# Seven block products for the up product, and a down product summed in PSUM

**Profile.** One profiled execution on the slowest core, in us unless ns is written; L12 is line 12 of the kernel. 1 busy time (PEld: TensorE's weight loads), 2 busy tenths in 40 slices (PEclk: granted clock), 3 DMA queues, 4 the chain that ended last, 5 costly groups with the idle time before them and its releaser, 6 DMA issues.

```text
span 1465.4 us, 20742 instructions
## 1 busy us (share of the span) xinstructions
PE 1431.7 (98%) x8521; PEld 1302.1 (89%) x8521; DVE 712.6 (49%) x1199; ACT 465.7 (32%) x689; POOL 74.3 (5%) x127
## 2 busy tenths in 40 slices
PE   7999999989999999999999999999999999999996
PEld 7999988956677889999999999999999999999895
DVE  6415443177786545535353535344444435353528
ACT  6324434066576434221221212121212121212123
POOL 3000003021000020000000000000000000000001
PEclk9999999999999999999999999999999999999998
DMA  7121113135414233111111111111111111111107
GB/s 248 60 59 58 51 61 113 62 105 177 140 45 144 87 92 125 58 29 58 29 57 29 57 29 57 29 56 29 47 39 36 50 29 57 29 57 29 43 1 178
DMA packets 80813, 100.32 MB, mean 68 GB/s; under 512 B 4474, under 2 KB 64667, under 8 KB 80614
## 3 DMA queue, kind: packets, MB, share of 16 engines
q1 hardware_dynamic: 71608, 67.73, 15.4%
q0 software_dynamic: 9152, 31.84, 6.9%
HBM read 82.93 MB, written 16.62 MB: 68 GB/s over the span
## 4 chain that ended last, share of the span: by engine, by line
PE 95%; DVE 3%; ACT 1%; issue 1%; DMA 0%; SPq 0%; DVEq 0%; ACTq 0%
PE PS L1576 51%; PE PS L1944 19%; PE PS L1912 6%; PE PS L1677 5%; PE PS L1565 5%; PE PS L1752 3%; PE PS L1827 2%; PE PS L1600 2%; PE PS L1683 1%; PE PS L1869 1%; DVE f_acc L1514 1%; PE PS L1842 1%; DVE f_acc L1542 1%; PE PS L1775 1%; DMA gains<-in_norm_g 0%
## 5 line engine op out<-in xcount | busy, mean ns | idle before, releaser
L1576 PE MATMUL PS<-act_hi,w_hi 128*128 128x384 f32 x1152 | 208.7, 335 | 0.0
L1576 PE MATMUL PS<-act_hi,w_lo 128*128 128x384 f32 x1152 | 207.9, 334 | 0.0
L1576 PE MATMUL PS<-act_lo,w_hi 128*128 128x384 f32 x1152 | 207.9, 334 | 0.0
L1576 PEld LDWEIGHTS PS<-act_hi,w_hi 128*128 128x128 f32 x1152 | 200.6, 188 | 0.9
L1576 PEld LDWEIGHTS PS<-act_hi,w_lo 128*128 128x128 f32 x1152 | 200.4, 188 | 0.0
L1576 PEld LDWEIGHTS PS<-act_lo,w_hi 128*128 128x128 f32 x1152 | 200.4, 188 | 0.0
L1514 DVE TENSOR_TENSOR f_acc<-f_acc,PS 128x512 f32<-128x512 f32 x216 | 145.3, 686 | 76.8 <-PE PS L1944 76.8
L1944 PE MATMUL PS<-w_hi,f_lo 128*128 128x512 f32 x432 | 168.3, 390 | 0.0
L1944 PE MATMUL PS<-w_lo,f_hi 128*128 128x512 f32 x432 | 168.3, 389 | 0.0
L1944 PE MATMUL PS<-w_hi,f_hi 128*128 128x512 f32 x432 | 168.2, 389 | 0.0
L1035 ACT ACTIVATE w_hi<-raw 128x1024 fp32r<-128x1024 f32 x72 | 72.1, 1048 | 225.5 <-PE PS L1944 219.5
(11 more groups left out here) (349 smaller groups left out, 1893.6 us busy)
## 6 DMA issues: line engine op xcount, KB each, us to landing
raw<-in_w_up SPq DMA_DIRECT2D x48, 512.0 KB, 4.7
raw<-in_w_down SPq DMA_DIRECT2D x24, 512.0 KB, 3.9
raw<-in_w_in SPq DMA_DIRECT2D x18, 512.0 KB, 4.7
x_in<-in_x_prompt SPq DMA_DIRECT2D x8, 512.0 KB, 5.5
raw<-in_w_out SPq DMA_DIRECT2D x8, 512.0 KB, 3.5
x_res<-in_x_prompt SPq DMA_DIRECT2D x8, 512.0 KB, 4.2
out_y_prompt<-x POOLq DMA_DIRECT2D x8, 512.0 KB, 5.2
out_y_prompt<-f_acc POOLq DMA_DIRECT2D x6, 512.0 KB, 8.3
```

The lines of the kernel that those rows point to most:

```text
L1576: last = pe.matmul(PS[0:width, banks + c, 0:CW], w(wp, k), acts[ap][:, k, c * CW:(c + 1) * CW], start=(n == 0 and k == 0), stop=(n == 2 an ...
```

**Old kernel.**

| what | before |
|---|---|
| span of the profiled execution | 1465.4 us |
| its place beside the timed runs | 1467.38 to 1467.98 us |
| mean granted TensorE clock | 0.995 |
| TensorE busy | 1431.7 us (98%) |
| VectorE busy | 712.6 us (49%) |
| ScalarE busy | 465.7 us (32%) |
| 1000 to 1100 us: TensorE, VectorE, ScalarE busy | 100.00, 41.93, 22.60 us |
| the same stretch: DMA engines busy, rate | share 0.14, 42 GB/s |
| convolution step on VectorE, 1168 columns | 1.44 us |
| at the end: square of a token tile (two, one after the other) | 1.16 us |
| at the end: scaled product of a token tile | 1.28 us |
| at the end: two additions of 512 columns | 1.20 us |

**Reference program.**

```python
    h2 = rms_norm(x, norm_g[2])
    gate, val = jnp.split(h2 @ w_up, 2, axis=-1)
    gate_c, ffn_conv_new = causal_dwconv(gate, ffn_conv_h, ffn_conv_w, ffn_conv_b)
    f = (jax.nn.gelu(gate_c) * val) @ w_down
    x = x + rms_norm(f, norm_g[3])
```

**Modification.** The operands of the up product for token chunks 0 and 1 are taken as 2 x 2 blocks: K in two halves of 512, output in gate and val, tokens in two chunks. Their 8 block products become 7, of sums of weight blocks (VectorE, for each tile) and of token blocks (made once). Three of the seven are chained in one PSUM bank, copied out after each. The third chunk is computed as before. f goes to DRAM, tile by tile. Then the down product runs over three groups of three token tiles, 24 steps of K each, and its sum stays in PSUM; each step loads a block of w_down and one of f. The rows x + f of the first six token tiles are finished among the steps of the next group. The additions to f_acc are gone.

```diff
+            def product(bank, weight, moving, start=True, stop=True):
+                for m, (wp, xp) in enumerate(((0, 0), (0, 1), (1, 0))):
+                    for k in range(KH):
+                        last = pe.matmul(PS[:, bank, 0:PW], up_weight(weight, wp)[:, k, :], moving(xp)[:, k, :],
+                                         start=start and m == 0 and k == 0, stop=stop and m == 2 and k == KH - 1,
+                                         skip_group_check=bank == B_CHAIN)
+                return last
...
+            def up_tile(j):
+                pe.wait_ge(u3_copied, j)
+                left_products(j, False)
+                pe.wait_ge(gate_evac, j)
+                cg_product()
+                p6_product(j)
+                p5_product(j)
+                p3_product(j)
+                p4_product(j)
+                p7_product(j)
+                pe.wait_ge(f_ready, j)
+                cv_product()
...
+            def weight_sums(j):
+                w11, w12, w21, w22 = raw_gate[:, 0], raw_gate[:, 1], raw_val[:, 0], raw_val[:, 1]
+                dve.wait_ge(up_gate_loaded, j * 16 + 16)
+                dve.wait_ge(up_val_loaded, j * 16 + 16)
+                dve.tensor_tensor(sum_of("s1"), w21, w22, ALU.add).then_inc(sums_ready, 1)
+                dve.wait_ge(sums_ready, j * 4 + 1)
+                dve.tensor_tensor(sum_of("s2"), sum_of("s1"), w11, ALU.subtract).then_inc(sums_ready, 1)
+                dve.wait_ge(sums_ready, j * 4 + 2)
+                dve.tensor_tensor(sum_of("s4"), w12, sum_of("s2"), ALU.subtract).then_inc(sums_ready, 1)
+                dve.tensor_tensor(sum_of("s3"), w11, w21, ALU.subtract).then_inc(sums_ready, 1)
...
+            def up_tile(j, last):
+                val_lo(j)
+                if not (isinstance(j, int) and j == 1):
+                    dve.wait_ge(f_stored, j * 16 - 16)
+                make_f(j - 1)
+                history(j)
+                left_sum(j)
+                if not last:
+                    gate_lo(j + 1)
+                    weight_sums(j + 1)
+                    sum_lo(j + 1, "s2", S2)
+                right_sum(j)
+                if not last:
+                    sum_lo(j + 1, "s1", S1)
+                right_rest(j)
+                convolve(j)
+                if not last:
+                    sum_lo(j + 1, "s4", S4)
+                val_sums(j)
+                if not last:
+                    sum_lo(j + 1, "s3", S3)
...
-            def add_output(g, q):
-                dve.wait_ge(down_done, g * 18 + (q + 1))
-                acc = f_acc[:, q // 2, (q % 2) * 512:(q % 2 + 1) * 512]
-                dve.tensor_tensor(acc, acc, PS[:, bank_of(q), :], ALU.add).then_inc(added, 1)
...
+            def down_lo(n):
+                dve.wait_ge(dw_hi_ready, n + 1)
+                subtract(down_weight(n, 1), raw[:, n % 2, :], down_weight(n, 0)).then_inc(down_lo_ready, 1)
+                dve.wait_ge(f_hi_ready, n + 1)
+                subtract(f_split[:, n % 4, 1, :], f_raw[:, n % 2, :], f_split[:, n % 4, 0, :]).then_inc(down_lo_ready, 1)
...
+            for n in range(NSTEPS_D):
+                if n == 2:
+                    dve.wait_ge(f_stored, 16 * (FT - 1))
+                    make_f(FT - 1)
+                if n in (FT + 3, 2 * FT + 3):
+                    for t in range(3 * (n // FT - 1), 3 * (n // FT)):
+                        finish(t)
+                down_lo(n)
+            for t in range(6, NT):
+                finish(t)
...
+            def load_down(n):
+                tiles, k = divmod(n, FT)
+                if n == 0:
+                    sp.wait_ge(up_lo_ready, (FT - 1) * 6 + GATE)
+                    sp.wait_ge(sums_ready, 4 * FT)
+                elif n == 1:
+                    sp.wait_ge(up_lo_ready, (FT - 1) * 6 + VAL)
+                else:
+                    sp.wait_ge(down_lo_ready, 2 * (n - 1))
+                sp.dma_start(raw[:, n % 2, :], w_down[k * P:(k + 1) * P, :]).then_inc(dw_loaded[n % 2], 16)
+                if n == 0:
+                    sp.wait_ge(p6_done, FT)
+                if n < FT:
+                    sp.wait_ge(f_stored, 16 * (k + 1))
+                sp.dma_start(f_raw[:, n % 2, :], f_dram[k * P:(k + 1) * P, tiles * PW:(tiles + 1) * PW])\
+                  .then_inc(f_loaded[n % 2], 16)
...
+            for n in range(NSTEPS_D):
+                if n == FT - 2:
+                    store_f(FT - 1)
+                load_down(n)
+                if n == 2:
+                    sp.wait_ge(x1_stored, 16 * NT)
+                    sp.wait_ge(cv_done, FT)
+                    sp.dma_start(x1_back[:, 0:NPT, :], tile_rows(yp, 0, NPT)).then_inc(x1_loaded, 16)
+                    sp.dma_start(x1_back[:, NPT, :], ys).then_inc(x1_loaded, 16)
...
+            def down_step(n):
+                tiles, k = divmod(n, FT)
+                pe.wait_ge(down_lo_ready, 2 * n + 2)
+                for i in range(3):
+                    q = 3 * tiles + i
+                    if k == 0 and q == 3:
                         pe.wait_ge(ffn_rows_ready, 6)
+                    if k == 0 and q >= 4:
+                        pe.wait_ge(down_taken, q - 3)
+                    for h in range(2):
+                        for m, (fp, wp) in enumerate(((0, 0), (0, 1), (1, 0))):
+                            last = pe.matmul(PS[:, down_banks(q) + h, :], f_split[:, n % 4, fp, i * P:(i + 1) * P],
+                                             down_weight(n, wp)[:, h * 512:(h + 1) * 512],
+                                             start=(k == 0 and m == 0), stop=(k == FT - 1 and m == 2))
```

More of the change, by code:

```diff
@@ L45 @@
 FT = DFF // P
-FG = 2
-NG = FT // FG
+PW = CW
+KH = KD // 2
+NSTEPS_D = 3 * FT
 NREL = 192
@@ L52 @@
 BIG = 1e30
-NACC = 6
 START = 3e38
@@ L216, in stores_until, with is_left, is_right, is_second @@
     return sum(len(STORES[q]) for q in range(s + 1) if q % 2 == slot)
-def bank_of(q):
-    return (6 + q) % 8
+def is_left(t):
+    return t < 3
+def is_right(t):
+    return 3 <= t < 6
+def is_second(i):
+    t = W_OUT_ORDER[i]
+    return t < 6 and W_OUT_ORDER.index((t + 3) % 6) < i
+B_CHAIN, B_P2, B_P3, B_P5, B_CG, B_P4, B_CV = 0, 1, 2, 3, 4, 6, 7
+GATE, S2, S1, S4, S3, VAL = range(1, 7)
+def down_banks(q):
+    return 2 * (q % 4)
 class Chain:
@@ L628, in _, with load_up_gate, load_up_val @@
                   .then_inc(gain2_loaded, 16)
[L630 to L642, removed]
+            def load_up_gate(j, c0):
+                sp.dma_start(raw[:, 0, :].rearrange("p (k c) -> p k c", k=KD),
+                             w_up[:, c0].rearrange("(k p) c -> p k c", p=P)).then_inc(up_gate_loaded, 16)
+            def load_up_val(j, c0):
+                sp.dma_start(raw[:, 1, :].rearrange("p (k c) -> p k c", k=KD),
+                             w_up[:, c0].rearrange("(k p) c -> p k c", p=P)).then_inc(up_val_loaded, 16)
+            sp.wait_ge(w_lo_ready, R_OUT + 7)
+            load_up_gate(0, slice(0, P))
+            sp.wait_ge(w_lo_ready, R_OUT + 8)
+            load_up_val(0, slice(DFF, DFF + P))
             for t in range(NT):
@@ L657, in _ @@
[L657 to L665, removed]
@@ L799, in _, with fourth_operand, store_x1 @@
             load_cache_v("cache_band_v")
-            for t in range(NT):
+            def fourth_operand(t, n):
+                pool.wait_ge(t2_ready, n + 1)
+                left = mix[:, KH:KD, t * P:(t + 1) * P]
+                pool.tensor_tensor(left, mix[:, KH:KD, PW + t * P:PW + (t + 1) * P], left, ALU.subtract)\
+                    .then_inc(t4_ready, 1)
+            made = 0
+            def store_x1(t):
                 pool.wait_ge(x1_ready, t + 1)
                 pool.dma_start(rows_of(yp, ys, W_OUT_ORDER[t]), x1[:, :]).then_inc(x1_stored, 16)
[L804 to L822, removed]
+            for t in range(NT - 1):
+                store_x1(t)
+                if t >= 1 and is_second(t - 1):
+                    fourth_operand(W_OUT_ORDER[t - 1] % 3, made)
+                    made += 1
+            assert made == 3
+            store_x1(NT - 1)
+            pool.wait_ge(ffn_rows_ready, 6)
+            pool.dma_start(o["ffn_conv_p"].rearrange("l b k c -> (l b k) c"), ffn_rows[0:FH, :]).then_inc(stored, 16)
+            pool.dma_start(o["ffn_conv_s"].rearrange("l b k c -> (l b k) c"), ffn_rows[FH:18, :]).then_inc(stored, 16)
+            pool.wait_ge(stored, 16 * 8)
         @block.scalar
@@ L1030, in _, with part_hi, gate_hi, sum_hi @@
                 mix_hi(t)
[L1032 to L1046, removed]
+            def part_hi(source, dst):
+                return act.activation(dst, source, ACT.Copy)
+            def gate_hi(j):
+                act.wait_ge(up_gate_loaded, j * 16 + 16)
+                part_hi(raw_gate, gate_weights(0)).then_inc(up_hi_ready, 1)
+            def sum_hi(j, name, made):
+                act.wait_ge(sums_ready, j * 4 + made)
+                part_hi(sum_of(name), up_weight(name, 0)).then_inc(up_hi_ready, 1)
+            def val_hi(j):
```

(250 more changed lines are left out.)

336 lines of the change are left out of this document (185 added, 151 removed).

**Estimate beforehand.** The prediction took TensorE to bound the kernel in the up and down products, with room on VectorE. It summed 1467.85 - 50 - 21 + 13 + 4 + 8 = 1422 us, range 1405 to 1444.

**Outcome.**

| | before | after |
|---|---|---|
| device time, median | 1467.91 us (1467.38 to 1467.98) | 1479.13 us (1476.43 to 1482.55) |
| span of the profiled execution | 1465.4 us | 1480.4 us |
| mean granted TensorE clock | 0.995 | 0.981 |
| TensorE busy | 1431.7 us | 1403.2 us |
| VectorE busy | 712.6 us | 832.0 us |

The account below looks back on a forecast made before the run.

Parts of the forecast that it names:

- 50 us off by fewer matmuls: Up product: 12 fewer matmuls in each of 24 tiles, 288 in all, 0.173 us apart, so 50 us go.
- 21 us off at the end: Kernel end: six of nine token tiles finish during the down product; three take about 9 us, not 30: 21 us less.
- 25 us added: Added costs: 13 us at the up product's start, 4 us stall from x1, 8 us finishing token tiles in the stream.
- its price for feeding the down product: Down product: loads and splits keep up with the steps; only the x1 load stalls it, by some 4 us.
- it just fits: Down product: one raw buffer's landing and splitting take 7.3 us, within two steps of 7.7 us.
- The slower branch that the prediction named: Down product: loads fall behind, 72 steps take 4.9 us, not 3.87, adding 74 us, near 1496 us; chance of slower 0.05.
- The load of x1: Down product's load queue: 4.5 MB of x1 take 11 us and stall the product by some 4 us.
- The start of the up product: First tile of the up product: waits for token operands and weight sums, 13 us by count of operations.
- No stall in steady state, but it is close: Up product tiles: some 20 us of added VectorE work against 132 matmuls, 22.9 us, so no stall.
- The finishing of token tiles in the stream: Down product: finishing token tiles among its steps costs some 8 us.
- The 278 us for the down product's 1296 matmuls: Down product: it keeps its 1296 matmuls, taken as 278 us; a step of 18 matmuls is 3.87 us.

**Why the prediction was wrong: the saving was there, and was spent at the starts of the two products.**

The forecast was 1422 us: 50 us off by fewer matmuls, 21 us off at the end, and 25 us added. Measured were 1479.13 us against 1467.91. A step below is one of the 72 pieces of the changed kernel's down product, counted from 0, with 18 matmuls and one block of w_down each. The two profiled executions are made up as follows (us):

| | before | after |
|---|---|---|
| ahead of the feed-forward part's first matmul | 555.7 | 557.4 |
| up product, matmuls at 0.1733 us | 599.0 | 549.1 |
| down product, 1296 matmuls at 0.2270 us | 294.2 | 294.2 |
| all else on TensorE in both products | 4.5 | |
| all else in the up product | | 21.6 |
| all else in the down product | | 48.6 |
| after the last matmul | 12.1 | 9.5 |

The rows add up to 1465.5 and 1480.4 us; the two spans are 1465.4 and 1480.4 us.

- **The main cause, not in the sum at all: the order of ScalarE's work in the down product.** For six steps (4 to 9) ScalarE, having split a step, waited to copy state rows of the convolution that TensorE transposes only after that same step. Four buffers for split steps were there, and none could be filled ahead. TensorE, with nothing to do, waited 3.35 us ahead of each of steps 5 to 10, and steps 3 to 9 took 61.1 us. With the six copies put five steps later, and nothing else changed, the same steps took 33.7 us and the kernel 1448.83 us: 30.3 us less, which turns a kernel 11 us slower than before into one 19 us faster. The step of the prediction that failed here is its price for feeding the down product, 4 us of stall, all of it for x1. It compared the time of a raw buffer's round with the time of two steps (7.3 against 7.7 us) and found that "it just fits". That held in steady state, where steps follow at 4.12 us and TensorE is full; it says nothing of what else stands in ScalarE's order. Where loads did come late, ScalarE waiting 5.9 us for w_down until 1400.72 us, the steps split ahead hid it, and TensorE did not wait. The slower branch that the prediction named, 72 steps of 4.9 us by late loads, was the right place with the wrong mechanism and the wrong extent: 9.7 us a step for four steps, and 8.2 for the fifth.
- **The end was misread.** The prediction said that the last matmuls of the kernel before end at 1435 us and that VectorE's additions and finishing follow until 1463, which it priced at 30 us. 1435 us is where the chain of waits leaves TensorE, for VectorE, which worked beside it. TensorE went on until 1453.3 us, and only 12.1 us followed. After the change 9.5 us follow, close to the 9 us forecast. The gain was 2.6 us, not 21: 18 us of the miss. This is read from the two traces; no run tested it.
- **The load of x1**, the 4.5 MB of residual rows that f is added to, was put at 4 us of stall. It took 16 us to land in place of 11, and TensorE waited for 9.1 us. With x1 loaded in nine pieces later on, the time fell by 8.8 us. The mechanism was right, the size was off: the rate was taken from two transfers of 0.5 and 1 MB.
- **The start of the up product** was put at 13 us. It lost 21.6 us, read from the trace; no run tested it: 14.7 us of waits for VectorE's splits, and the rest mostly in matmuls behind these waits, at a granted clock of 0.50 from 570.3 to 574.0 us, and one block of transposes. TensorE in the changed kernel (line 2238 is the up product), from its first wait on:

```profile
570.34 4.18 PE L2238 MATMUL PS<-t_split,up_split 128*128 128x384 f32 x12 [8.54 <-DVE up_split L1346]
...
575.88 2.59 PE L2238 MATMUL PS<-t_split,up_split 128*128 128x384 f32 x12
```

  Twelve matmuls of one shape take 4.18 us behind a wait of 8.54 us, and the next twelve 2.59 us; in the steady tiles twelve take 2.1 us.
- **The 50 us of the dropped product were right**, in mechanism and in size. With both delays of the down product taken away, making one of the seven products twice in 23 tiles cost 49.3 us, 47.8 by count. "No stall in steady state, but it is close" was right too, and too careful: VectorE is busy for 68 of 100 us there.
- **The finishing of token tiles in the stream** was put at 8 us and was about 5 at most: with both delays gone, TensorE waited for 1.6 us on it, and the down product was some 5 us over its matmuls at 0.2270 us and its transposes.
- **A reading that the sum did not need was wrong too.** The 278 us for the down product's 1296 matmuls are 19% of the span, the share of the chain of waits that this line had. The chain leaves TensorE early at the end, so the share is too small: the matmuls follow by 0.2270 us, 294.2 us in all, and a step of 18 takes 4.09 us, not 3.87.

The forecast missed by 57 us. The order of the copies is 30 of them, the end 18, the start of the up product 9, x1 some 5, and the finishing gave 3 back; these make 59, as no part is known to better than a microsecond or two.

With both delays taken away the kernel takes 1439.3 us, 28.6 us under the kernel before. So the change was worth what its start in the up product (21.6 us) left of the 50 us; as written it lost 39.8 us more, in the down product.

**What to carry to other kernels.**

A pipeline with buffers to run ahead runs ahead only as far as the strictest wait in each engine's order: when a small piece of side work is put in an engine's stream, ask whether it waits for the consumer's current step, for then it undoes all the buffers. Read the end of an engine from its own busy time, not from where the chain of waits leaves it: work moved out from behind that point saves nothing while that engine is still at work. A large transfer ahead of a small one in the queue that feeds a tight loop can hold the loop up by more than the work that lies ready: here 4.5 MB cost 9 us, and cut in pieces and spread over later steps it cost no wait.

**What the runs showed of the hardware.**

TensorE's granted clock fell behind five of six waits of only 3.35 us. In the changed kernel, through the step of the down product that starts at 1173.44 us behind such a wait (the stretch; its length; busy time and count of five engines; then the granted clock, here 0.60, 0.50, 0.78 and 1.00; share of the DMA engines; GB/s):

```profile
1173.44:1175.00 1.56, 1.56 (x4) 1.28 (x5) 0.00 (x0) 0.00 (x0) 0.00 (x0) 0.60 0.34 89
1175.00:1176.50 1.50, 1.50 (x5) 1.14 (x4) 0.00 (x0) 0.00 (x0) 0.00 (x0) 0.50 0.96 353
1176.50:1178.00 1.50, 1.50 (x7) 1.17 (x6) 0.00 (x0) 0.00 (x0) 0.00 (x0) 0.78 0.10 35
1178.00:1179.40 1.40, 1.40 (x9) 1.05 (x8) 0.00 (x0) 0.00 (x0) 0.00 (x0) 1.00 0.00 0
```

Behind the wait, the clock falls to half of full speed (1.2 of 2.4 GHz) and is full again before the step ends. Three steps later it did not fall:

```profile
1173.44 5.97 PE L2343 MATMUL PS<-dw,f_split 128*128 128x512 f32 x18 [3.35 <-DVE f_split L1346]
...
1202.76 4.38 PE L2343 MATMUL PS<-dw,f_split 128*128 128x512 f32 x18 [3.35 <-DVE f_split L1346]
```

The wait ahead is as long, but the granted clock was 1.00 from 1202.76 us on, and the 18 matmuls took 4.38 us, not 5.97. So 1.6 us of the 5.6 us that a step of 9.7 us loses are the clock's. With x1 loaded later, too, the fifth of these steps was spared (4.41 us behind 3.35 us of wait, the four ahead of it 5.95 to 6.01 us); no run shows why. With the copies later the waits were gone, and 18 matmuls took 4.36 us. The Trainium skill, "TensorE: Matmul & The Clock Gate", section "HAM oscillation — how this bites in real kernels", tells of a loop in which each burst of matmuls starts slowed down because of the wait for DMA ahead of it; this trace agrees for five of the six steps, behind waits for another engine, and not for the sixth.

Back-to-back matmuls of float32r parts, each with a weight load of its own, follow by 0.1733 us at 384 columns (24 in 4.16 us) and by 0.2270 us at 512 (108 in 24.52 us), at full clock. The first holds in both kernels; the second is of the kernel before, and in the changed one 12 steps of 18 follow by 4.12 us, 0.2291 us a matmul. The Trainium skill, the same page, section "Back-to-back issue gap", gives columns / 2.4 + 2.5 ns for the isolated gap of a single matmul at full clock, by which it would be 0.1625 and 0.2158 us, an estimate, and about 131 ns at 512 columns for a sustained stream of weight load and matmul pairs. The measured gaps are 11 ns over the isolated ones at both sizes and far over the 131 ns, and the measurement decides.

The 4.0 MB and 0.5 MB of x1, issued together in one queue, landed 15.2 and 16.3 us after their issue in one order or the other, and the load of w_down issued next was used 17 us after its issue (1129.90 to 1146.95 us), where the median landing is 3.6 us:

```profile
raw<-in_w_down SPq DMA_DIRECT2D x72, 512.0 KB, 3.6
```
